# The out-projection's weight in sixteen pieces over three chunk pairs instead of one load

## The chip, the cores and the metric

The kernel runs as one program on all 8 cores of one Trainium2 chip. The time is the device time of the slowest core in microseconds. Each core computes 128 of the 1024 tokens of the output.

## What is computed

A decoder block: a modulated RMSNorm, one input projection, a causal pooling mixer and a chunked gated DeltaNet with 6 heads, one output projection with a gated residual, then a second modulated norm with a SwiGLU part and a final norm. The lines that matter here:

```python
proj = hn @ w_in[l]
u, qkv, z, b, a = jnp.split(proj, splits, axis=-1)
y_pool = pool_mixer(u, w_pool[l], pool_scale[l])
y_gdn = gated_deltanet_mixer(qkv, z, b, a, conv_w[l], a_log[l], dt_bias[l], gdn_norm_gain[l])
mix = jnp.concatenate([y_pool, y_gdn], axis=-1) @ w_out[l]
h = h + gt_m * mix
# the recurrence over chunks inside gated_deltanet_mixer
v_new = u_c - jnp.einsum('bhik,bhkv->bhiv', w_c, state)
state = state * exp(g_last) + einsum('bhik,bhiv->bhkv', k_c * exp(g_last - g_c), v_new)
```

`w_out` is 1024 x 1024 float32, 4 MB.

## The kernel before

Every engine has its own instruction stream, written out by hand, with semaphores between them. Each core holds a window of the sequence that ends in its own 128 tokens, projects keys and values for 8 chunks of 128 tokens into the SBUF tile `kv` (6 KB per partition and chunk, `kv` begins at offset `KV0`), then goes through the chunks in four pairs (0 and 1, 2 and 3, 4 and 5, 6 and 7; loop at line 1991). For a pair, TensorE makes key products (`kk`), transposes keys and values (`keys`, `values`), and inverts a triangular matrix per head in six levels (`level_x`, `level_y`, lines 1885 to 1932), with very many 32x32 matmuls issued at line 1882. Between the levels of one pair it carries the recurrence of the pair before it: `k_state`, `v_new` and `state_delta` (line 2016). So `k_state(1)` comes in the third level of the pair 2 and 3, `k_state(3)` in that of the pair 4 and 5, `k_state(5)` in that of the pair 6 and 7. All their matmuls are recorded at line 1804, those of `decay_args` at 1797. `query_products` is in the pair 6 and 7 alone, where the other pairs have `decay_args`. `keep_clock` (line 1594) issues matmuls whose product is not used. ScalarE copies each level's product out of PSUM (`Xq`, and `Xh` for the last level, line 952).

The weight of the out-projection, `wo`, 32 KB per partition, lies at `KV0`, over the `kv` rows of chunks 0 to 5. It may be written only when those chunks are no longer read. SyncE issues nearly all loads, in one order. Around the change it is: `d_load(0)` (first part of the down weight), the wait for the last reads of chunks 0 to 5, the `wo` load, the wait for the state of chunk 7, `g_load(0)` and `g_load(1)` (gate and up weights), and the other `g_load`s, each behind its own wait. `s_ks`, `s_kk` and `s_vtr` count the two head groups of each chunk for the state products, the key products and the transposed values. TensorE waits for `wo` at line 2050, behind the last chunk's products, and reads it in `out_project` at line 2045. GpSimd splits the first two gate and up halves in two numbers each (lines 777 and 778).

Of the kernel before, what the change touches and what calls it, by code (L numbers as in the profile page):

```python
# [23 lines left out]
P = 128  # L24
D, SEQ = 1024, 1024
KT = D // P
# [11 lines left out]
HALF = 512  # L38
# [64 lines left out]
def build_program():  # L103
    nc = bass.Bass("TRN2", target_bir_lowering=False)

    def dram(name, shape, kind="ExternalInput"):
        return nc.dram_tensor(name, shape, F32, kind=kind).ap()
# [18 lines left out]
    w_out = dram("w_out", [D, D])  # L126
# [6 lines left out]
    def at(name, off, free, dt=F32):  # L133
        n = 2 if dt == BF16 else 4
        for f in free:
            n *= f
        assert SBUF_BASE + off + n <= SBUF_END, (name, off, n)
        return nc.alloc_sbuf_tensor_at(name, [P] + list(free), dt, offset=SBUF_BASE + off)
# [144 lines left out]
    wo = at("wo", KV0, [KT, D])  # L283
# [35 lines left out]
    with ctx:  # L319
        ps = ctx.enter_context(nc.psum_tensor("ps", [P, 8, HALF], F32))  # L320

        def sem(name):
            return ctx.enter_context(nc.semaphore(name))
# [108 lines left out]
        s_wo = sem("w_out_loaded")  # L432
# [80 lines left out]
        def _(sy):  # L513
# [40 lines left out]
            for n in range(NKV):  # L554
                done = AT[("kv", max(n + 1, 2))] if n + 1 < NKV else NM
# [31 lines left out]
            sy.wait_ge(s_proj, NS)  # L587
            d_load(0)

            sy.wait_ge(s_ks, 2 * 6)  # L590
            sy.wait_ge(s_kk, 2 * 6)
            sy.wait_ge(s_vtr, 2 * 6)
            sy.dma_start(wo[:, :, :], w_out.rearrange("(k p) n -> p k n", p=P)).then_inc(s_wo, 16)

            sy.wait_ge(s_s, 2 * LAST)
            for h in range(2):
# [989 lines left out]
        def _(pe):  # L1586
# [76 lines left out]
            for k in range(KT):  # L1663
                for b in range(2):
                    r = slice(b * HALF, (b + 1) * HALF)
# [381 lines left out]
                                     stop=(k == KT - 1))  # L2047
                return last

            pe.wait_ge(s_wo, 16)  # L2050
            for b in range(2):
                out_project(b, range(PT))
            pe.wait_ge(s_y6, 1)
# [10 lines left out]
            for b in range(2):  # L2064
                for n in range(4):
                    k = 4 * b + n
# [131 lines left out]
```

## Time and profile before

| | us |
|---|---|
| median of 3 runs | 597.61 |
| lowest and highest | 595.21, 602.8 |
| the profiled execution | 595.09 |
| its span, slowest core (core 0) | 593.5 |
| spans of the 8 cores | 581.9 to 593.5 |
| core 3 | 593.0 |

The span runs from the first to the last instruction of a core; the profiled execution's own time is 1.6 us above it. Times in the rows below count from the start of the span. The granted clock is TensorE's, as a share of 2.4 GHz, with two levels, 2.4 and 1.2 GHz.

### The profile page before, as it was taken

To read this page: it belongs to the slowest core of one execution; us is meant where nothing else is said; L and a number is where in the kernel's file an instruction comes from. 1 tells how busy PE (TensorE), PEld (TensorE's weight loads), DVE (VectorE), ACT (ScalarE), POOL (GpSimd) and SP (SyncE) were. 2 spreads that over 40 slices of the span, in tenths; PEclk is the share of its full clock that TensorE was granted. 3 is DMA by queue.
4 is the path that set the end of the run, shared out by engine and by line. 5 is a ranking of instruction groups with operands and counts; after the bars stand their busy time and mean duration, and the time that the engine had idled before them with its cause. 6 is when DMAs were issued, how large, how long until landed. Compare 5 with 4: busy or idle time off the path is not lost.

```text
span 593.5 us, 15073 instructions; the slowest of 8 cores (581.9 to 593.5 us)
## 1 busy us (share of the span) xinstructions
PE 526.4 (89%) x6095; PEld 411.3 (69%) x6095; DVE 381.8 (64%) x624; ACT 217.7 (37%) x311; POOL 197.2 (33%) x133
## 2 busy tenths in 40 slices
PE   0989999999898998988987899999879879999993
PEld 0558778888686887866765667767667637888882
DVE  2578438578966889692547546547424438988944
ACT  3354332323240332513250142151116218866822
POOL 8845614302441677651353052050002820000000
PEclk9999978999898999879988989999979999999998
DMA  8988324544555663013200000000075869999420
GB/s 223 305 288 264 117 72 137 147 142 146 155 196 167 205 208 130 2 56 103 76 2 1 5 4 2 5 3 2 4 285 181 308 211 269 348 340 385 158 107 36
DMA packets 18376, 85.98 MB, mean 145 GB/s; under 512 B 2116, under 2 KB 2820, under 8 KB 13060
## 3 DMA queue, kind: packets, MB, share of 16 engines
q1 hardware_dynamic: 17312, 83.43, 42.7%
q10 hardware_dynamic: 772, 1.51, 0.9%
q8 instruction: 49, 0.80, 0.6%
q0 software_dynamic: 224, 0.08, 0.3%
q14 instruction: 19, 0.16, 0.1%
HBM read 84.49 MB, written 0.52 MB: 143 GB/s over the span
## 4 chain that ended last, share of the span: by engine, by line
PE 64%; DMA 10%; DVE 8%; issue 7%; ACT 6%; POOL 3%; SPq 1%; DVEq 0%; ACTq 0%; POOLq 0%
PE ps L1690 11%; PE ps L1882 8%; PE ps L1804 7%; PE ps L1594 7%; PE ps L2085 6%; DMA w_raw<-w_in 5%; DMA ada_mw<-w_adam 5%; PE ps L2115 4%; PE ps L2090 3%; PE ps L1744 3%; PE ps L1656 2%; PE ps L2045 2%; PE ps L1852 2%; POOL w_lo L682 1%; ACT Um L964 1%
## 5 line engine op out<-in xcount | busy, mean ns | idle before, releaser
L682 POOL TENSOR_TENSOR w_lo<-w_raw,w_hi 128x1024 fp32r<-128x1024 f32 x26 | 67.8, 2618 | 119.3 <-ACT w_hi L821 119.3
L1594 PE MATMUL ps<-ones,tri 128*128 128x512 bf16 x212 | 62.7, 420 | 7.7 <-ACT Um L964 2.8
L821 ACT ACTIVATE w_hi<-w_raw 128x1024 fp32r<-128x1024 f32 x26 | 27.5, 1058 | 97.3 <-DMA w_raw<-w_in 97.3
L1690 PE MATMUL ps<-hn_hi,w_lo 128*128 128x512 f32 x160 | 54.8, 425 | 0.4 <-POOL w_lo L682 0.4
L952 ACT ACTIVATE Xq<-ps 128x192 f32<-128x192 f32 x40 | 13.2, 331 | 111.9 <-PE ps L1882 111.9
L1206 DVE SCALAR_TENSOR_TENSOR ada_acc<-ada_w,cols,ada_acc 128x1024 f32<-128x1024 f32 x28 | 49.2, 1756 | 5.2 <-DMA ada_w<-w_ada 2.4
L1690 PE MATMUL ps<-hn_lo,w_hi 128*128 128x512 f32 x160 | 51.6, 405 | 0.0
L1690 PE MATMUL ps<-hn_hi,w_hi 128*128 128x512 f32 x160 | 51.1, 401 | 0.0
L1137 DVE SCALAR_TENSOR_TENSOR acc<-ps,cols,acc 128x1023 f32<-128x1023 f32 (+2 forms) x36 | 46.1, 1279 | 3.6
L1535 DVE TENSOR_TENSOR g_lo<-g_raw,g_hi 128x2048 fp32r<-128x2048 f32 x20 | 44.9, 2286 | 3.9 <-ACT g_hi L926 3.9
L1594 PEld LDWEIGHTS ps<-ones,tri 128*128 128x128 bf16 x212 | 19.4, 107 | 27.5 <-issue 17.9
L926 ACT ACTIVATE g_hi<-g_raw 128x2048 fp32r<-128x2048 f32 x20 | 37.2, 1916 | 0.0
L1690 PEld LDWEIGHTS ps<-hn_lo,w_hi 128*128 128x128 f32 x160 | 31.4, 197 | 7.2
L1690 PEld LDWEIGHTS ps<-hn_hi,w_lo 128*128 128x128 f32 x160 | 30.6, 199 | 8.2 <-issue 3.0
L1690 PEld LDWEIGHTS ps<-hn_hi,w_hi 128*128 128x128 f32 x160 | 31.2, 195 | 7.1
L2085 PE MATMUL ps<-g_lo,h2n_hi 128*128 128x512 f32 x88 | 34.4, 391 | 1.9 <-ACT h2n_hi L1030 1.5
L697 POOL TENSOR_TENSOR slg_hi<-tri,gl_hi 128x768 fp32r<-128x768 f32 x8 | 11.8, 1469 | 71.4 <-PE ps L1797 71.4
L1882 PEld LDWEIGHTS ps<-Tq,NA 32*32 32x32 f32 x1728 | 20.9, 108 | 20.9 <-issue 20.6
L791 POOL TENSOR_TENSOR fstat<-fstat,mhalf 128x1 f32<-128x1 f32 x1 | 0.6, 551 | 103.6 <-DVE fstat L1504 103.6
L2085 PE MATMUL ps<-g_hi,h2n_hi 128*128 128x512 f32 x88 | 34.3, 389 | 0.0
L1882 PE MATMUL ps<-Xq,Uq 32*32 32x32 f32 x1632 | 25.1, 195 | 7.3 <-issue 7.3
L1882 PEld LDWEIGHTS ps<-Xq,Uq 32*32 32x32 f32 x1632 | 21.1, 107 | 12.9 <-issue 11.9
(275 smaller groups left out, 1183.5 us busy)
## 6 DMA issues: line engine op xcount, KB each, us to landing
g_raw<-w_gu SPq DMA_DIRECT2D x22, 1024.0 KB, 10.3
ada_w<-w_ada SPq DMA_DIRECT2D x32, 512.0 KB, 5.0
w_raw<-w_in SPq DMA_DIRECT2D x26, 512.0 KB, 5.3
d_raw<-w_down SPq DMA_DIRECT2D x11, 1024.0 KB, 8.6
ada_mw<-w_adam SPq DMA_DIRECT2D x8, 1024.0 KB, 13.8
hn_f<-x_t SPq DMA_DIRECT2D x8, 512.0 KB, 11.1
wo<-w_out SPq DMA_DIRECT2D x1, 4096.0 KB, 14.8
gate_m<-b_ada ACTq DMA_DIRECT2D x1, 512.0 KB, 5.4
```

The costliest lines, as they stand in the source:

```text
L682: g.tensor_tensor(w_lo[slot(t)][:, :, :], w_raw[slot(t)][:, :, :], w_hi[slot(t)][:, :, :].bitcast(F32), ALU.subtract).then_inc(s_wlo, 1)
L821: a.activation(w_hi[slot(t)][:, :, :], w_raw[slot(t)][:, :, :], ACT.Copy).then_inc(s_whi, 1)
L926: a.activation(g_hi[h % GH][:, :, :], g_raw[h % GS][:, :, :], ACT.Copy).then_inc(s_ghi, 1)
L1137: last = v.scalar_tensor_tensor(out=dst[:, back:SEQ], in0=src[:, 0:SEQ - back], scalar=conv_col(j, HEADS + n), in1=dst[:, back:SEQ], op0=A ...
L1206: v.scalar_tensor_tensor(out=ada_acc[:, :], in0=ada_w[q % AW][:, :], scalar=ccol, in1=ada_acc[:, :], op0=ALU.mult, op1=ALU.add).then_inc(s ...
L1535: v.tensor_tensor(g_lo[h % GS][:, :, :], g_raw[h % GS][:, :, :], g_hi[h % GH][:, :, :].bitcast(F32), ALU.subtract).then_inc(s_glo, 1)
L1594: t_.matmul(ps[:, b, :], tri[:, :].bitcast(BF16)[:, 0:P], ones[:, :].bitcast(BF16).unsqueeze(1).to_broadcast([P, 2, 2 * P]), start=True, s ...
L1690: last = t_.matmul(ps[:, bank + b, :], w[slot(t)][:, k, :], h[:, k, b * HALF:(b + 1) * HALF], start=(k == 0 and i == 0), stop=(k == KT - 1 ...
L1804: last = t_.matmul(ps[:, b, n * P:(n + 1) * P], lhs(h), rhs(h), start=True, stop=True)
L1882: return t_.matmul(ps[row:row + size, b, col:col + size], lhs, rhs, start=True, stop=True)
L2085: t_.matmul(ps[:, 2 + j % 3, :], h2n_hi[:, half * KH + n, :], w[:, n, :], start=(half == 0 and i == 0), stop=False)
L2115: last = t_.matmul(ps[:, 6 + b, :], h[j % 2][:, n, :], w[j % len(w)][:, n, b * HALF:(b + 1) * HALF], start=(j == 0 and n == 0 and i == 0), ...
```

## The change

The load of `wo` becomes sixteen loads: for each of the 8 row tiles `k` of 128 input rows, two halves `b` of 512 columns. Row tiles 0 to 2 are issued when chunks 0 and 1 are done with, 3 to 5 when chunks 2 and 3 are, 6 and 7 when chunks 4 and 5 are. Every piece but the first is issued only when the one before it has landed. TensorE's wait before the out-projection is for all sixteen.

```diff
-            sy.wait_ge(s_ks, 2 * 6)
-            sy.wait_ge(s_kk, 2 * 6)
-            sy.wait_ge(s_vtr, 2 * 6)
-            sy.dma_start(wo[:, :, :], w_out.rearrange("(k p) n -> p k n", p=P)).then_inc(s_wo, 16)
+            for done, ks in ((2, range(0, 3)), (4, range(3, 6)), (6, range(6, KT))):
+                sy.wait_ge(s_ks, 2 * done)
+                sy.wait_ge(s_kk, 2 * done)
+                sy.wait_ge(s_vtr, 2 * done)
+                for k in ks:
+                    for b in range(2):
+                        if k or b:
+                            sy.wait_ge(s_wo, 16 * (2 * k + b))
+                        r = slice(b * HALF, (b + 1) * HALF)
+                        sy.dma_start(wo[:, k, r], w_out[k * P:(k + 1) * P, r]).then_inc(s_wo, 16)
@@
-            pe.wait_ge(s_wo, 16)
+            pe.wait_ge(s_wo, 16 * 2 * KT)
```

## Rows read from the trace of the kernel before

**Rows 1.** The page: span, busy time by engine, granted clock and DMA share in 40 slices

```profile
span 593.5 us, 15073 instructions; the slowest of 8 cores (581.9 to 593.5 us)
PE 526.4 (89%) x6095; PEld 411.3 (69%) x6095; DVE 381.8 (64%) x624; ACT 217.7 (37%) x311; POOL 197.2 (33%) x133
...
PEclk9999978999898999879988989999979999999998
DMA  8988324544555663013200000000075869999420
```

**Rows 2.** Waits of SyncE's DMA queue: us in total, times, longest

```profile
SPq L590 <- PE ps L1804: 138.9, 1, 138.9
...
SPq L595 <- DVE Sm L1413: 19.4, 1, 19.4
```

**Rows 3.** Issues of SyncE in order of time: start us, us, what

```profile
291.97 0.33 SPq L582 DMA_DIRECT2D d_raw<-w_down  x1
431.36 0.39 SPq L593 DMA_DIRECT2D wo<-w_out  x1
451.24 31.50 SPq L578 DMA_DIRECT2D g_raw<-w_gu  x9
```

**Rows 4.** Core 0 by stretch: busy us by engine, then clock, DMA share, GB/s

```profile
386.30:402.70 16.40, 14.67 (x390) 10.74 (x388) 6.31 (x21) 8.87 (x23) 8.18 (x7) 1.00 0.02 4
342.90:359.50 16.60, 15.52 (x390) 10.88 (x389) 7.42 (x22) 8.83 (x24) 12.17 (x10) 0.92 0.02 3
431.20:453.20 22.00, 17.65 (x394) 13.39 (x393) 7.35 (x23) 7.15 (x20) 0.00 (x0) 0.84 0.57 203
```

**Rows 5.** The chain in order of time, core 0: start us, us, what

```profile
388.52 0.90 PE ps L1797 x4
...
389.79 0.58 issue
...
394.79 0.56 PE ps L1797 x2
...
427.29 1.25 issue
...
429.64 1.53 PE ps L1804 x12
...
431.98 1.74 issue
...
435.70 2.48 PE ps L1804 x12
...
438.67 1.75 issue
```

**Rows 6.** Core 3 by stretch, columns as in rows 4

```profile
428.50:451.70 23.20, 17.42 (x394) 13.26 (x392) 7.52 (x23) 7.12 (x19) 0.00 (x0) 0.85 0.57 188
```

**Rows 7.** The chain in order of time, core 3

```profile
418.79 1.74 issue
...
433.20 4.04 issue
```

**Rows 8.** The chain in order of time, core 6

```profile
429.63 5.14 issue
```

**Rows 9.** The page: instruction queue, and issues with KB each, us to landing

```profile
q8 instruction: 49, 0.80, 0.6%
...
wo<-w_out SPq DMA_DIRECT2D x1, 4096.0 KB, 14.8
...
xo<-x_own SPq DMA_DIRECT2D x1, 512.0 KB, 4.2
...
out<-fin SPq DMA_DIRECT2D x1, 256.0 KB, 2.1
```

**Rows 10.** DMA queues of core 0 from 386.3 to 402.7 us: packets, MB

```profile
q8 instruction: 4, 0.07, 1.7%
```

**Rows 11.** Order of time on TensorE and on GpSimd, core 0

```profile
466.28 3.60 PE L2045 MATMUL ps<-wo,yT 128*128 128x512 f32 x8
...
460.21 1.89 POOL L777 CAST g_hi<-g_raw 128x2048 fp32r<-128x2048 f32 x1
```

## The prediction

> **What bounds the kernel now.** I read the top of the page first. The profiled execution has a span of 593.5 us on its slowest core and TensorE is busy for 89% of it [rows 1]. The sliced rows show the stretch that matters here: after nine slices at 0 the DMA row leaps to 7 in slice 30, and in the same slice the granted TensorE clock is 7 tenths [rows 1]. A slice is 593.5 / 40 = 14.8 us, so slice 30 is 430 to 445 us.
>
> Next, the DMA queue of SyncE. It stands at line 590 for 138.9 us, until the products with the key states of chunk 5 have been made, issues the weight `wo` at 431.36 and then waits another 19.4 us before the first `g_load` at 451.24 [rows 2, 3]. The load lands 14.8 us after its issue [rows 9], at about 446.2. TensorE first reads `wo` at 466.28 [rows 11]. So the load is 20 us early; no one waits for its data. If the weight's arrival were all, the change would be worth nothing.
>
> Then I compared two stretches that do nearly the same work, both from the last `k_state` product of an odd chunk to the second `Xh` copy of that chunk pair: 386.3 to 402.7 for chunks 4 and 5, without any data transfer, and 431.2 to 453.2 for chunks 6 and 7, with the `wo` load [rows 4]. 390 and 394 matmuls, but 16.4 against 22.0 us, granted clock 1.00 against 0.84, DMA share 0.02 against 0.57 [rows 4]. The program differs there in one thing: two `decay_args` (0.90 and 0.56 us) stand in the one, `query_products` (12 matmuls, about 1.6 us at full clock, by the 1.53 us of the 12 before it) in the other [rows 5]. That is 0.1 us. Hence 22.0 - 16.4 - 0.1 = 5.5 us are lost on core 0 while the load is in flight.
>
> The chain in order of time says where. In chunks 4 and 5 TensorE has one longer gap named "issue" (it waits for nothing that the profile shows), 0.58 us. During the load there are two, 1.74 and 1.75 us, so 2.9 us more [rows 5]. Behind the first, the clock goes to half (0.84 over 22 us is 22 x 0.16 / 0.5 = 7.0 us at 1.2 instead of 2.4 GHz), and 12 matmuls that took 1.53 us take 2.48 [rows 4, 5]. The rest, 5.5 - 2.9 = 2.6 us, is this clock. Core 3, with a span of 593.0 us nearly as late, needs 23.2 us at clock 0.85 for the same stretch [rows 6], which is 6.7 us more than 16.4 + 0.1. Its gap is 4.04 us, the longest of core 6 is 5.14 us [rows 7, 8]. Before the load, core 3's longest nearby is 1.74 us [rows 7].
>
> What is the gap? The instruction queue q8 brings 49 packets with 0.80 MB, 16 KB each [rows 9]. TensorE has 12,190 of the 15,073 instructions [rows 1], and 0.80 MB / 12,190 is 66 bytes, so I read q8 as TensorE's program. Four such packets fall into the 16.4 us of chunks 4 and 5 [rows 10], one every 4 us, since 32x32 matmuls use up instructions quickly. My reading: a program packet that has to queue with 4 MB of `wo` comes late, TensorE runs dry, and the pause then brings the clock down. The Trainium skill (Runtime: NRT & Kernel Launch, Instruction fetch mechanics) says that programs are refilled in 16 KiB blocks over the engine's own DMA queue, and that crossing a block is mostly hidden. The block size agrees with q8's packets. "Mostly hidden" would leave the gaps without a cause in the transfer and makes the change worth 0; it is rival B below.
>
> **The change, part by part.** Removed: the one 4 MB issue at 431.36. With it go up to 5.5 us on core 0 and 6.7 us on core 3. Before the change core 0 ends 0.5 us after core 3, so core 0's 5.5 us count for the slowest core.
>
> Added: 16 pieces of 128 rows of 2 KB, 256 KB each, with at most one in flight. The nearest row is the 256 KB `out` store from SyncE's queue, 2.1 us to landing; `xo`, 512 KB, took 4.2 us [rows 9]. So a piece costs 2.1 to 4.2 us, plus what SyncE takes to go on to the next; I take 2.7, near the row of equal size. The Trainium skill (DMA: Bandwidth & Descriptors, Anatomy of one DMA) gives about 2.0 us fixed plus bytes over 436 GB/s, for the GpSimd path; as an estimate that is 2.6 us per piece, and it speaks against splitting: 42 us of transfers for 12. The sum does not hang on it, since nobody waits for the pieces as long as they fit.
>
> They fit. By line order the first six go when `k_state(1)` is done, at about 342.9, where the stretch of chunks 2 and 3 begins [rows 4]: landed by 342.9 + 6 x 2.7 = 359. The next six start at 386.3 and end at 402.5. The last four start at 431.4 and end at 442.2, at 4.2 us each at 448.2. The release of the last four does not move, because `done` is still 6. SyncE's next duty, `g_load(0)` at 451.24, moves forward with TensorE to about 446; the bounds are no delay and 2.4 us. Its taker, the copy on GpSimd at line 777, runs at 460.21 right behind other work of GpSimd [rows 11]. I take 0. TensorE's wait for 256 instead of 16 has 24 us of room at 466.28 less the gain [rows 11]. The 15 more issues and the waits between them stand on SyncE, which had 138.9 and 19.4 us of idle waiting there [rows 2]; nothing else is queued in between, as `d_load(0)` went at 291.97 [rows 3]. Cost 0.
>
> What does cost: program packets that meet a piece. There are about 4 in each of the first two stretches and 3 beside the last four pieces, 11 in all [rows 10]. A packet can be held up by no more than one piece's data: by the rate of the old load, 14.8 x 256 / 4096 = 0.93 us. Bounds: nothing, and 11 x 0.93 = 10.2 us. A piece's data move for 0.93 of about 2.7 us, a third of the time, and a hit waits for part of it: 11 x 1/3 x 0.6 = 2.2 us. Some of this is slack (one longer gap in four packets in chunks 4 and 5), so I take 1.3 us. Clock: gaps of 1.25 us on core 0 and 1.74 us elsewhere were mostly followed by full clock [rows 5, 7], so I take 0; the bound is one half-clock spell of the size above, 2.6 us, in each of the three stretches.
>
> Sum: -5.5 + 1.3 = -4.2 us. Behind 453 us the chain hangs on TensorE and the loads are released by its progress, so I let the gain go through to the end. On the profiled execution's own time, 595.09 us (1.6 us around its span), that makes 590.9. The three runs have a median of 597.61, 2.5 us higher, so I forecast 597.61 - 4.2 = 593.4 us.
>
> **Rivals.**
> A, the forecast: the burst made the stalls, most of them go. From -5.5 - 1.2 (if the slowest core is one like core 3) to -2 us: 591 to 595.5. Chance 0.62.
>
> B, nothing is gained: the gaps belong to this place of the program (`query_products` and the packets around it) and stay; time 597.6, 596 to 599. For it: core 0 has a gap of 1.25 us at 427.29, before the load [rows 5]. Against it: 4.04 and 5.14 us are found on no undisturbed stretch, and the clock stays at 1.00 through chunks 4 and 5 [rows 4, 7, 8]. Chance 0.20.
>
> C, slower: the disturbance is spread and not removed. Each of 11 packets is held up by the full 0.93 us, 10.2 us, against 5.5 removed: +4.7, so 602.3; with one half-clock spell more in each stretch, 3 x 2.6, 610.1. It decides from 5.5 / 11 = 0.5 us per packet on. For it: transfers are now in flight for 43 us instead of 15, in stretches that were free of them. Against it: a piece is a sixteenth of the queue that stood there. Chance 0.13.
>
> D, the pieces are late: at over (446 - 431.4) / 4 = 3.6 us each, `g_load(0)` is the next thing late. At 4.2 us it is late by 2.4 us, and if GpSimd has no room left all of it shows: 593.4 + 2.4 = 595.8. Chance 0.05.
>
> **From this to the numbers.** Two per cent, about what a measurement of this kernel can tell from no change, is 12 us: faster means under 585.7, slower over 609.6. No case reaches 585.7, only the random part of the runs (595.2 to 602.8) could: 0.04. Slower needs C with all its clock spells: 0.04. Within 2%: 0.92. The range takes A whole, D, B, and the near part of C, and at the lower end 3 us for runs that scatter: 588 to 600.
>
> **What would show it.** Right: the stretch from the last `k_state(5)` product to the second `Xh` copy shrinks from 22.0 to 17 to 18.5 us at clock near 1.00; no "issue" gap over 2 us there on any core; the stretches of chunks 2 and 3 and of 4 and 5 grow by less than 1 us each; pieces land in 2 to 3.5 us; `g_load(0)` is issued about 4 us earlier. Wrong: the long gap stays at the same matmuls without the burst (B); stretches at 343 and 386 grow by over 2 us with clock under 0.9 (C); SyncE issues `g_load(0)` right behind the last piece and GpSimd waits for it (D). The forecast would also fail if the time saved by 453 us came back in the gate and up part as waits for `g_raw`.

## The result, and the profile after

| | before | after |
|---|---|---|
| median of 20 runs each, us | 597.97 | 594.56 |
| lowest | 591.76 | 587.66 |
| profiled execution, us | 595.09 | 590.27 |
| its span, slowest core | 593.5 (core 0) | 588.7 (core 5) |

The ratio after to before is 0.9934, with a 95% interval of 0.9908 to 0.996: 3.9 us less of 597.97. It is a small gain, clear of no change and inside 2%. (Ratios here and below leave out executions in which one die ran slow, while the medians and the row "e3 again" of the table below do not.)

The page of the changed kernel, same lines as [rows 1]:

```profile
span 588.7 us, 15109 instructions; the slowest of 8 cores (580.0 to 588.7 us)
PE 525.6 (89%) x6095; PEld 408.8 (69%) x6095; DVE 384.6 (65%) x624; ACT 217.6 (37%) x311; POOL 196.8 (33%) x133
...
PEclk9979999989999999879968999989999999999997
DMA  8979224544465663013100011021026959999420
```

TensorE's busy time and its number of instructions are what they were. The DMA row has its 7 in slice 30 no more: the load is now ones and twos between slices 24 and 30. The clock row shows 9 in slice 30 where it was 7, and 8 in slice 27 (383 to 397 us), where it was 9. (The 6 in slice 21 was an 8 before; it lies ahead of the first piece.)

SyncE's queue in order of time, and its waits, core 5, against [rows 2, 3]:

```profile
343.16 97.45 SPq L599 DMA_DIRECT2D wo<-w_out  x16
445.26 21.01 SPq L578 DMA_DIRECT2D g_raw<-w_gu  x8
```

```profile
SPq L591 <- PE ps L1810: 109.6, 3, 51.9
SPq L597 <- DMA wo<-w_out: 33.2, 13, 3.6
...
SPq L601 <- DVE Sm L1419: 4.6, 1, 4.6
```

The sixteen issues go out between 343.2 and 440.6, three waits for the chunk pairs among them. Behind the last piece SyncE still stands 4.6 us at line 601 before `g_load(0)` may go, where it stood 19.4: the pieces take up most of its room but not all.

The three stretches on core 5, columns as in [rows 4], then core 6's second and third:

```profile
343.00:358.50 15.50, 14.42 (x390) 10.58 (x389) 7.43 (x22) 8.83 (x23) 12.16 (x10) 1.00 0.28 88
384.80:403.80 19.00, 16.32 (x391) 12.25 (x389) 6.38 (x21) 8.87 (x23) 8.19 (x7) 0.91 0.29 85
431.60:447.60 16.00, 14.42 (x394) 10.74 (x392) 7.41 (x23) 7.12 (x19) 0.00 (x0) 1.00 0.27 70
```

```profile
382.80:401.90 19.10, 16.27 (x390) 12.04 (x388) 6.29 (x21) 8.87 (x23) 8.19 (x7) 0.91 0.27 86
430.60:446.60 16.00, 14.34 (x395) 10.77 (x393) 7.41 (x23) 7.12 (x19) 0.00 (x0) 1.00 0.22 69
```

This is the whole result in five lines. The last pair, 22.0 us at clock 0.84 before [rows 4], takes 16.0 at full clock, with the same 394 matmuls. Chunks 4 and 5, 16.4 us before, take 19.0 at clock 0.91. Chunks 2 and 3 take no longer on this core. The chain in order of time shows where the second stretch loses, on core 5 and then on core 6:

```profile
388.51 1.40 issue
...
391.08 2.80 PE ps L1810 x12
```

```profile
386.27 1.68 issue
...
388.87 2.86 PE ps L1810 x12
```

It is the old pattern, smaller: a pause of 1.4 to 1.7 us where there had been 0.58 [rows 5], then the half clock, under which 12 matmuls take 2.8 us in place of 1.5. In the last pair the longest pause on core 5's chain is 0.48 us. On all eight cores, the longest pause of each within chunks 4 and 5 is 0.65 us on the mean before and 1.36 after; within the last pair it is 3.45 before and 0.64 after.

The same marks (end of the last `k_state` product of the odd chunk, start of the second `Xh` copy), read on all eight cores, give these means in us. "Between" is from the second `Xh` copy of chunks 4 and 5 to the start of the last pair's stretch; "end" is from its end to the end of the span. The kernels stand in the order in which the text comes to them; each line is one execution, and the last column differs from chip to chip.

| kernel | chunks 2, 3 | chunks 4, 5 | between | last pair | end |
|---|---|---|---|---|---|
| before | 15.7 | 16.5 | 27.3 | 22.2 | 140.9 |
| the change | 15.9 | 18.4 | 27.9 | 16.1 | 141.2 |
| e3, no load | 15.5 | 16.5 | 26.5 | 16.0 | 150.2 |
| e3 again | 15.7 | 16.2 | 26.8 | 15.7 | 141.7 |
| e1, pieces at once | 15.7 | 16.5 | 27.3 | 20.9 | 148.9 |
| e2, three loads | 17.4 | 19.9 | 27.9 | 18.1 | 149.4 |
| e5, paced, old place | 15.5 | 16.3 | 27.0 | 15.9 | 178.2 |
| c1, the change | 16.2 | 16.9 | 26.9 | 16.0 | 149.7 |
| c2, the change | 15.6 | 18.0 | 27.4 | 16.0 | 144.0 |
| e4, 512 KB | 15.6 | 19.4 | 27.3 | 16.6 | 149.7 |
| e6, 128 KB | 15.6 | 17.0 | 28.1 | 15.9 | 140.9 |
| v1 | 15.8 | 16.4 | 27.7 | 16.1 | 149.4 |
| v1 again | 15.7 | 16.4 | 28.4 | 16.4 | 150.6 |

Last, who takes the pieces and what comes behind them (core 5; issues with KB each and us to landing, then TensorE and GpSimd in order of time, against [rows 9, 11]):

```profile
wo<-w_out SPq DMA_DIRECT2D x16, 256.0 KB, 2.7
```

```profile
460.74 3.60 PE L2051 MATMUL ps<-wo,yT 128*128 128x512 f32 x8
```

```profile
450.20 4.52 POOL L778 TENSOR_TENSOR d_lo<-d_raw,d_hi 128x2048 fp32r<-128x2048 f32 x1 [51.08 <-ACT d_hi L939]
454.67 1.89 POOL L783 CAST g_hi<-g_raw 128x2048 fp32r<-128x2048 f32 x1
```

The last pieces have landed by 444, 17 us before TensorE reads `wo`. GpSimd goes from one operation to the next without waiting for `g_raw`.

### The profile page after: what moved, and what is told of

It is laid out like the page before. It is cut to its first block, busy times and chain, and to the rows that moved or that the text cites. A ratio compares the mean times of both kernels' runs of the same rounds, so it can differ in the third digit from the quotient of the medians.

```text
span 588.7 us, 15109 instructions; the slowest of 8 cores (580.0 to 588.7 us)
## 1 busy us (share of the span) xinstructions
PE 525.6 (89%) x6095; PEld 408.8 (69%) x6095; DVE 384.6 (65%) x624; ACT 217.6 (37%) x311; POOL 196.8 (33%) x133
## 4 chain that ended last, share of the span: by engine, by line
PE 59%; DVE 11%; DMA 10%; issue 8%; ACT 6%; POOL 3%; SPq 2%; DVEq 0%; POOLq 0%; ACTq 0%
PE ps L1888 9%; PE ps L1810 7%; PE ps L1696 7%; PE ps L1600 7%; PE ps L2091 6%; PE ps L2121 5%; DMA w_raw<-w_in 5%; DMA ada_mw<-w_adam 5%; PE ps L2096 3%; DVE ada_acc L1212 3%; PE ps L1662 2%; PE ps L1750 2%; PE ps L2051 2%; PE ps L1858 2%; PE ps L1631 2%
## 5 line engine op out<-in xcount | busy, mean ns | idle before, releaser
L827 ACT ACTIVATE w_hi<-w_raw 128x1024 fp32r<-128x1024 f32 x26 | 27.4, 1058 | 92.6 <-DMA w_raw<-w_in 92.6
L1600 PEld LDWEIGHTS ps<-ones,tri 128*128 128x128 bf16 x212 | 19.4, 107 | 28.2 <-issue 19.1
L1547 DVE TENSOR_TENSOR d_lo<-d_raw,d_hi 128x2048 fp32r<-128x2048 f32 x10 | 22.9, 2289 | 10.9 <-ACT d_hi L939 10.9
```

Source lines behind the costliest of these rows:

```text
L827: a.activation(w_hi[slot(t)][:, :, :], w_raw[slot(t)][:, :, :], ACT.Copy).then_inc(s_whi, 1)
L1600: t_.matmul(ps[:, b, :], tri[:, :].bitcast(BF16)[:, 0:P], ones[:, :].bitcast(BF16).unsqueeze(1).to_broadcast([P, 2, 2 * P]), start=True, s ...
```

## The experiments

Theory: the 4 MB in SyncE's queue hold up TensorE's program packets; TensorE runs dry, pauses, and the pause brings its clock down. Rivals: the gaps belong to that place of the program; the size of one transfer counts, not the depth of the queue; spreading the load counts, not pacing it. Three groups share a chip each, and its runs of the kernel before: e1, e2, e3 and v1; c1, v1 again, e4 and e5; c2, e3 again and e6. e6 again is on a chip of its own.

**e3: no load.** From the kernel before:

```diff
-            sy.dma_start(wo[:, :, :], w_out.rearrange("(k p) n -> p k n", p=P)).then_inc(s_wo, 16)
...
-                                     wo[:, k, b * HALF:(b + 1) * HALF], start=(k == 0),
+                                     kv[:, k % 5, 4 * b:4 * b + 4, :].rearrange("p h n -> p (h n)"),
...
-            pe.wait_ge(s_wo, 16)
```

> The weight of the out-projection is not loaded at all, and out_project multiplies by what lies in kv instead, in matmuls of the same number and form; all else is the kernel before. This is the bound of what the transfer costs in any form. By the theory (burst holds up program packets, pause lowers the clock): stretch of the last pair 15.8 to 16.6 us, that of chunks 4 and 5 16.4 to 16.9 us, so 5.5 to 6 us less than before: ratio 0.989 to 0.992, and 1.5 to 2 us faster than the changed kernel. By the rival that the gaps belong to this place of the program, the stretch stays above 20 us and the ratio at 1.00.

Measured: ratio 0.985 (0.9797 to 0.9904), the second time 0.9853 (0.9793 to 0.9912). Core 2, the stretches of chunks 4 and 5 and of the last pair:

```profile
384.00:400.40 16.40, 14.50 (x389) 10.65 (x388) 6.28 (x21) 8.89 (x23) 8.20 (x7) 1.00 0.01 3
427.70:443.20 15.50, 14.28 (x394) 10.72 (x393) 7.40 (x23) 7.14 (x19) 0.00 (x0) 1.00 0.10 27
```

Same instructions, same place, no transfer: 15.5 us at full clock. The rival that the gaps belong to this place has fallen. By the ratio the load cost 1.5% of the time (1 to 2% by the interval), more than the 0.8 to 1.1% expected, and no one had ever waited for its data. What stands behind `out_project` computes on other values in this kernel, so the stretches ahead of it are the safer measure: the first four columns of the table sum to 81.7 us before and to 74.5 and 74.4 without the load, 7.2 us or 1.2% less.

> Without the weight's load (out_project multiplies by what lies in kv), now beside the change. If the change has given back nearly all that a transfer can cost, the two are within 0.003 of each other. If the paced pieces still cost about half of what they save, as the ratios of the first chip job (0.985 without the load) and the second (0.991 for the change) would have it, this is 0.984 to 0.989 and 2.5 to 4.5 us under c2_change.

Its neighbour, the change:

> The changed kernel, as the neighbour of the next two on their chip. Ratio to before 0.988 to 0.996. Mean stretches over the eight cores: last pair about 16 us, chunks 4 and 5 between 16.5 and 18.5 us.

c2 gave 0.9967 (0.99 to 1.0033), e3 again 0.9853. The chip's runs scattered widely (before: 591.7 to 622.9), and each of the two ratios rests on two executions of the changed program, so the distance between them is not well measured. It leans to the second reading, that paced pieces still cost something.

**e1: the pieces at once.** Sixteen pieces at the old place, without waits between them:

```diff
+            for k in range(KT):
+                for b in range(2):
+                    r = slice(b * HALF, (b + 1) * HALF)
+                    sy.dma_start(wo[:, k, r], w_out[k * P:(k + 1) * P, r]).then_inc(s_wo, 16)
```

> The sixteen pieces are all issued back to back at the old place, once chunks 0 to 5 are done with, and none waits for the one before. If it is the depth of the queue that holds up TensorE's program packets, the stall is that of the kernel before: stretch from the k_state(5) product to the second Xh copy of the last pair 21 to 23 us, a gap of 3 us or more on most cores, clock about 0.85 there, ratio to before 0.995 to 1.005. If the size of one transfer were what matters (a 4 MB load is bad, 256 KB loads are good), the stretch falls to 16 to 18 us and the ratio to 0.993 or less. The issues alone last 16 x 0.33 = 5.3 us, so the queue fills a little more slowly; that could take up to 1 us off the stall.

Measured: ratio 0.9987 (0.9953 to 1.002), no change. Core 4's last pair, and the pauses in its chain:

```profile
429.30:455.10 25.80, 18.31 (x395) 13.90 (x393) 7.49 (x23) 7.15 (x20) 0.00 (x0) 0.80 0.54 167
```

```profile
430.10 1.47 issue
...
435.05 4.59 issue
...
446.36 1.43 issue
```

Cutting alone brings nothing that the ratio shows: pieces of 256 KB that stand in the queue together still stall TensorE. The stall is somewhat weaker than with 4 MB in one piece. Core 4 is the worst core; the longest pause is 3.2 us or more on three cores, 2.9 on a fourth and 1.5 to 1.8 on the other four, where over 3 us was expected on most. Over the cores the last pair takes 16.1 to 25.8 us, 20.9 on the mean against 22.2 before. That the slower filling of the queue makes this difference is likely and was not tested.

**e2: three loads.** The three places, one load each, no waits:

```diff
+                k0, k1 = ks[0], ks[-1] + 1
+                sy.dma_start(wo[:, k0:k1, :], w_out[k0 * P:k1 * P, :].rearrange(
+                    "(k p) n -> p k n", p=P)).then_inc(s_wo, 16)
```

> Three loads at the three places (row tiles 0 to 2, 3 to 5, 6 and 7: 1.5, 1.5 and 1 MB), none cut further, no wait between them. It tells the spreading over chunk pairs from the pacing. If pacing is what counts, each load makes a stall of its own behind its issue: gaps of 2 to 4 us in each of the three stretches, clock dips in each, ratio 0.998 to 1.010. If spreading is enough (about 5 us of transfer are too short to meet more than one program packet), the sum is that of the change: ratio 0.990 to 0.996.

Measured: ratio 1.0059 (1.0025 to 1.0093), slower than before. Core 1, the three stretches, the pause in the second, and the loads:

```profile
338.60:355.90 17.30, 14.75 (x390) 10.72 (x388) 7.43 (x22) 8.82 (x23) 12.47 (x10) 1.00 0.27 95
383.00:404.90 21.90, 16.88 (x391) 12.45 (x389) 6.34 (x21) 8.87 (x23) 8.17 (x7) 0.84 0.22 75
433.90:451.80 17.90, 14.55 (x394) 10.88 (x393) 7.41 (x23) 7.13 (x20) 0.00 (x0) 1.00 0.23 71
```

```profile
386.51 3.87 issue
```

```profile
wo<-w_out SPq DMA_DIRECT2D x2, 1536.0 KB, 7.6
wo<-w_out SPq DMA_DIRECT2D x1, 1024.0 KB, 5.0
```

The second burst makes a full stall: the longest pause there is 3.87 us on three cores, 4.97 on a fourth and 2.65 on a fifth. So 1.5 MB, in flight for 7.6 us, are enough for a pause of 3.9 us and a dip of the clock. The third burst, 1 MB, gives 2.1 to 2.9 us on five cores. The first one did not do what was expected (2 to 4 us in each stretch): behind its issue no pause is over 1.3 us, though the stretch grew from 15.7 to 17.4 us. The three stretches sum to 55.4 us, against 54.4 before. Spreading without pacing loses.

**e5: pacing without spreading.**

```diff
+            for k in range(KT):
+                for b in range(2):
+                    if k or b:
+                        sy.wait_ge(s_wo, 16 * (2 * k + b))
...
```

> All sixteen pieces are paced, but at the old place, once chunks 0 to 5 are done with: pacing without spreading. At 2.7 to 2.8 us each plus the step to the next, the last lands 46 to 48 us after the first issue, at about 472 where that was at 425. The stall of the last pair goes (stretch about 16 us). But TensorE wants wo at about 460 and g_load(0), due at about 442, is issued only at about 472. So a wait of 10 to 14 us for wo appears on TensorE, and GpSimd waits for g_raw: 10 to 25 us slower than before, ratio 1.02 to 1.04. It would show what the spreading over three pairs is for: room, and not less disturbance.

Measured: ratio 1.0349 (1.0303 to 1.0396). Core 4: issues, last pair, and the longest waits for a transfer.

```profile
427.72 47.39 SPq L598 DMA_DIRECT2D wo<-w_out  x16
475.20 3.17 SPq L578 DMA_DIRECT2D g_raw<-w_gu  x6
```

```profile
427.60:443.70 16.10, 14.52 (x396) 10.90 (x395) 7.35 (x23) 7.24 (x20) 0.00 (x0) 1.00 0.28 84
```

```profile
POOL g_hi L782 <- DMA g_raw<-w_gu: 31.8, 1, 31.8
...
PE ps L2050 <- DMA wo<-w_out: 22.2, 1, 22.2
```

The stall is gone by pacing alone, 16.1 us at full clock. What is lost is room: TensorE waits 22.2 us for `wo` (10 to 14 were expected), GpSimd 31.8 for `g_raw`. So the two parts of the change do different things: pacing takes the stall away, spreading pays for the time that pacing takes.

**e4, c1, e6: the size of a piece.** e4 has eight pieces of a whole row tile, e6 four to a row tile at the first two places:

```diff
# e4
+                for k in ks:
+                    if k:
+                        sy.wait_ge(s_wo, 16 * k)
+                    sy.dma_start(wo[:, k, :], w_out[k * P:(k + 1) * P, :]).then_inc(s_wo, 16)
# e6
+            for done, ks, nb in ((2, range(0, 3), 4), (4, range(3, 6), 4), (6, range(6, KT), 2)):
...
+                        r = slice(b * D // nb, (b + 1) * D // nb)
```

> The changed kernel once more, on the same chip and beside the kernels of this call. Both theories: ratio to before 0.990 to 0.997. In its profile the last pair's stretch is 15.7 to 16.6 us at clock 1.00, and the stretch of chunks 4 and 5 is 17 to 19 us with a clock dip on most cores.

> The change with one size altered: eight pieces of 512 KB (a whole row tile, 4 KB rows), each issued when the one before has landed. A program packet can now be held up by twice the data, and a transfer is in flight for less time in all (8 x about 4 us instead of 16 x 2.7). If the depth of the queue sets the loss, more and longer gaps come than in the change: stretches of chunks 2 and 3 and of 4 and 5 together 1 to 4 us longer than in c1_change, last pair 16 to 18 us, ratio 0.995 to 1.001. If it is only the time in flight that counts, it is equal to the change or better, 0.990 to 0.995.

> The change with smaller pieces at the first two places: 128 KB, four to a row tile (1 KB rows), 24 pieces, each paced; the last four stay at 256 KB. Continues the row 512, 256, 128 KB. If the data queued ahead of a program packet set the loss, chunks 4 and 5 take 16.3 to 17 us (19.4 at 512 KB, 16.9 and 18.4 at 256 KB) and the ratio is equal to the change or up to 0.003 lower. If the time in flight sets it, which is nearly doubled here, the stretches of chunks 2 and 3 and of 4 and 5 are over 1 us longer than in the change and the ratio is 0.994 to 0.999. The 12 pieces from about 385 us on take some 30 us and end before the last four are due.

> The version with 24 pieces of 128 KB and four of 256 KB once more, since its chip gave few comparable runs. If smaller pieces really beat the change, the ratio to before is 0.984 to 0.991 again. If the 0.9875 of the first time was scatter, it is 0.991 to 0.996, that of the change.

The third column is the length of chunks 4 and 5; the fourth is the longest pause in them; both are means over the cores.

| piece | ratio to before | chunks 4, 5 | longest pause |
|---|---|---|---|
| 512 KB (e4) | 0.9959 (0.9931 to 0.9987) | 19.4 | 1.96 |
| 256 KB (change, c1, c2) | 0.9934, 0.9913, 0.9967 | 18.4, 16.9, 18.0 | 1.36, 0.97, 1.31 |
| 128 KB (e6, e6 again) | 0.9875 (0.9819 to 0.9931), 0.9862 (0.9784 to 0.994) | 17.0, not read | 1.02, not read |
| none (e3, e3 again) | 0.985, 0.9853 | 16.5, 16.2 | 0.71, 0.57 |

The issues of e4 on core 1 and of e6 on core 6, KB each and us to landing:

```profile
wo<-w_out SPq DMA_DIRECT2D x8, 512.0 KB, 3.8
```

```profile
wo<-w_out SPq DMA_DIRECT2D x24, 128.0 KB, 2.3
wo<-w_out SPq DMA_DIRECT2D x4, 256.0 KB, 3.0
```

For the first six row tiles, 24 x 2.3 = 55 us are in flight at 128 KB, 12 x 2.7 = 32 at 256 and 6 x 3.8 = 23 at 512: in chunks 4 and 5 the loss goes down as the time in flight goes up. So the data queued ahead of a program packet count there, and not the time in flight. e4 was expected at 1 to 4 us over c1 in the first two stretches and has 35.0 against 33.1. The two runs of e6 agree, and both are under all three of the change; c2 and e6 stood on one chip, with two executions each in their ratios. But the pieces of 128 KB run on for longer, and "between" is 28.1 us in e6: chunks 4 and 5 and "between" sum to 45.1 there, against 46.3, 43.8 and 45.4 in the three of the change. The intervals overlap too, so that 128 KB beats the change is possible and not shown.

**v1: the pieces later in the pair.** The first twelve also wait for the diagonal blocks:

```diff
+            for done, um, ks in ((2, 4, range(0, 3)), (4, 6, range(3, 6)), (6, 6, range(6, KT))):
...
+                sy.wait_ge(s_um, um)
```

> As the change, but the first and the second six pieces wait also for the inverse's diagonal blocks of their pair (s_um at 4 and at 6), so they go out in the second half of the pair, where program packets come 8 to 10 us apart instead of 4. The last four are as in the change. If the 2 us that the change loses in the stretch of chunks 4 and 5 come from packets that meet pieces in its first half, that stretch falls from 18.9 to 16.5 to 17 us with no clock dip, and nothing new is lost later: ratio 0.989 to 0.993. If the loss only moves with the pieces (into the first products of the next pair), the ratio is that of the change, 0.993 to 0.996.

> The version whose first twelve pieces wait for the diagonal blocks of their pair, again, now on one chip with the change. If what its profile showed (stretch of chunks 4 and 5 back at 16.4 us instead of 18.4) reaches the end, it is 1 to 2 us faster than c1_change, a ratio of 0.987 to 0.993. If it is taken back later, the two are equal within 0.003.

Measured: 0.9931 (0.9901 to 0.9961) and 0.9929 (0.9896 to 0.9962), beside c1's 0.9913 (0.988 to 0.9945): no gain over the change. Chunks 4 and 5 are back at 16.4 us, as forecast, but the time between them and the last pair went to 27.7 and 28.4 us, from 26.5 and 26.8 without a load. Core 6 of the second run, the core that lost most, around that time:

```profile
398.00:415.00 17.00, 15.36 (x414) 11.68 (x413) 11.44 (x31) 2.31 (x6) 0.00 (x0) 1.00 0.25 80
415.00:430.00 15.00, 13.92 (x394) 10.50 (x386) 7.24 (x23) 1.33 (x4) 0.00 (x0) 0.77 0.07 22
```

The pieces now run on to past 410, among the first products of the next pair, and there the clock falls instead, to 0.77. In the second run five of eight cores had a half-clock spell between 408 and 423 us, in the first two, and of the 16 cores of the two runs without a load one. What is won in chunks 4 and 5 is lost again between the stretches. That the pieces themselves do it there is likely and not shown, since such spells also stand on three, none and three cores of the three executions of the change, whose pieces have landed by then.

## Why the prediction was right or wrong

The forecast was 593.4 us, 4.2 less than before; measured were 594.56 as median and 3.9 us less by the ratio. Step by step:

- **No one waits for the load, its cost is a stall.** Right. e3 shows it: the time is 1.5% less without the load, and the last pair 6.2 us shorter. The rows that carried this were the comparison of two like stretches [rows 4] and the pauses in the chain [rows 5, 7, 8].
- **The pause is a late program packet.** Right, and the traces show it more directly than the prediction did. On core 3 of the kernel before, the DMA queues from 428.0 to 434.6 us and from 434 to 438:

```profile
q1 hardware_dynamic: 281, 1.15, 50.7%
issues: line engine op xcount, KB each, median us to landing
wo<-w_out SPq DMA_DIRECT2D x1, 4096.0 KB, 17.3
```

```profile
q1 hardware_dynamic: 271, 1.11, 103.3%
q8 instruction: 1, 0.02, 1.6%
```

  For 6.6 us there is no q8 packet, where one had come every 4 us [rows 10]; the next starts at 434.65 and the pause of 4.04 us that began at 433.20 [rows 7] ends at 437.24. It is so on every core. Here is each core's longest pause in its last pair before the change, in us:

| core | pause from | length | start of the last q8 packet before its end | from there to its end |
|---|---|---|---|---|
| 0 | 438.67 | 1.75 | 438.10 | 2.3 |
| 1 | 426.38 | 2.94 | 426.79 | 2.5 |
| 2 | 429.65 | 3.49 | 430.65 | 2.5 |
| 3 | 433.20 | 4.04 | 434.65 | 2.6 |
| 4 | 423.91 | 3.22 | 424.69 | 2.4 |
| 5 | 425.91 | 4.31 | 427.90 | 2.3 |
| 6 | 429.63 | 5.14 | 432.07 | 2.7 |
| 7 | 428.23 | 2.69 | 428.65 | 2.3 |

  These packets start 6.3 to 8.5 us behind the ones before them, where the usual distance in such a stretch is near 4. In the first run of e3, without the load, every pause over 1 us between 330 and 450 us also ends 2.2 to 2.8 us behind the start of a packet. So the distance from packet to restart stays, and what the load changes is the start of the packet. The packet itself takes no longer, 0.9 to 1.4 us in both. (One exception was seen, on core 4 of e1: a packet took 3.1 us, and TensorE went on 4.5 us behind its start.) That the amount of queued data sets the delay (e1 against the change) fits a queue. The Trainium skill (DMA: Bandwidth & Descriptors, Queues, rings and completion order) says that an engine takes turns between queues by packets of some 9 to 17 descriptors, up to 64. As an estimate, 17 rows of 4 KB at the old load's rate per engine (256 KB in 14.8 us) are 3.9 us, and a 256 KB piece's 8 rows of 2 KB are 0.9 us; the trace agrees in size: 4.04 us on core 3, with 1.75 to 5.14 over the eight cores, and up to 1.7 us beside the pieces, of which 0.6 was there before. No run here shows the packets' limits themselves.
- **"Mostly hidden"** (the Trainium skill, Runtime: NRT & Kernel Launch, Instruction fetch mechanics), rival B: fallen by e3. Away from the load the pauses in the pairs are 0.4 to 1.7 us [rows 5, 7]; beside the 4 MB they are over 2.6 us on seven of eight cores and reach 5.1.
- **What is removed, 5.5 us on core 0.** About right: the mean of the last pair fell by 6.1 us, 22.2 to 16.1, and its clock is full. The sign asked for 17 to 18.5 us there; it went further. One reading behind the 5.5 does not hold. The first of core 0's two pauses, 1.74 us from 431.98, ends 2.5 us behind a packet that started at 431.24, before `wo` was issued at 431.36. From 431.2 to 431.3 us that packet is the only one moving:

```profile
q8 instruction: 1, 0.02, 67.6%
```

  So this pause, and the half clock behind it (434.2 to 437.7 us), are not shown to be the load's; the second pause is. On the other seven cores the longest pause begins after the issue.
- **What the pieces cost, 1.3 us for packets and 0 for the clock.** This term was mis-sized. Chunks 4 and 5 grew by 1.9 us on the mean (16.5 to 18.4), on six cores by over 2, "between" by 0.6 and chunks 2 and 3 by 0.2. The pause is 0.8 to 1.1 us longer on cores 5 and 6, near the bound of 0.93, and 0.7 on the mean; the rest, 1.2 us, is mostly the half clock behind it, seen on six cores. The forecast had set this to 0, since gaps up to 1.74 us were mostly followed by full clock. For its largest gap that was a wrong reading. Core 3, whose pause of 1.74 us runs from 418.79 to 420.53, goes at half clock behind it (0.50, the clock column):

```profile
421.20:424.60 3.40, 3.40 (x76) 1.60 (x78) 1.54 (x6) 0.33 (x1) 0.00 (x0) 0.50 0.02 5
```

  The sign given beforehand, that this stretch grows by less than 1 us, was missed. In the sum the two misses nearly cancel, which is luck in part: the gain was 0.6 us larger than forecast, the cost 1.4 us larger (1.9 + 0.6 + 0.2 against 1.3).
- **The pieces fit; rival D.** Right. 2.7 us to landing was the figure taken; from issue to issue core 6 needed 2.9 ((11.88 - 0.33) / 4):

```profile
386.05 11.88 SPq L599 DMA_DIRECT2D wo<-w_out  x5
```

  SyncE had 4.6 us left before `g_load(0)`. e5 shows what happens without this room.
- **Rival C, the disturbance is spread.** It is what e2 does, +0.6%, and by a third of the gain what the change itself does in chunks 4 and 5.
- **The gain goes through to the end.** Right to within 0.3 us: from the last pair to the end 140.9 before and 141.2 after.

What stays open: without a load the kernel is at 0.985, with the change at 0.991 to 0.997. By the first four columns of the table the load costs 7.2 us (81.7 against 74.5), and the change takes away 3.4, 5.7 and 4.7 of it (78.3, 76.0 in c1, 77.0 in c2). That leaves 1.5 to 3.8 us, 0.3 to 0.6%, less than the ratios say. The two profiled executions themselves are 0.6 us apart (596.8 for e3, 597.38 for c1, on different chips). Whether the rest is more than scatter was not settled.

## What to carry to other kernels

A load for which nobody waits can still be on the path: when an engine's instructions are short and many, compare a stretch with the transfer to a like one without, and look for pauses named "issue" and for a clock that falls behind them. The remedy is a shallow queue, one small piece in flight, started early enough that the slower transfer still lands in time; cutting alone gave no gain that was measured and spreading alone made it worse. Smaller pieces gave shorter pauses from 512 to 256 KB; whether 128 KB gains more was not shown.

## What the runs showed of the hardware that was not expected

1.5 MB were enough for the full stall (3.87 us on three cores and 4.97 on a fourth in e2); 4 MB were not needed. The delay of a program packet can be read off the trace: with or without the load, TensorE went on 2.2 to 2.8 us behind the start of a q8 packet, and in the kernel before those packets started 6.3 to 8.5 us apart beside the load instead of near 4. And a pause of 1.3 to 1.7 us was followed by the half clock on six of eight cores when it met chunks 4 and 5 beside the pieces: 12 matmuls at 2.80 and 2.86 us instead of 1.53. Elsewhere pauses of 1.6 and 1.7 us were followed by it on some cores (core 3 at 418.79 in the kernel before) and not on others (core 1 at 369.66 there). Its length alone doesn't tell what a pause costs in clock.
